# The opening of a two-block model kernel: products of zeros ahead, the meta tokens turned and normed in one batch, the first weight unit in two halves

## The chip, the cores and the metric

One NeuronCore of one Trainium2 chip runs the whole kernel. The metric is device time in microseconds of one execution; lower is better. The kernel before took 826.54 us (median of three runs, 826.33 to 826.83).

## What is computed

Two transformer-like blocks are applied to x (256 tokens by 1024). The first block puts 16 meta tokens ahead of x, which makes 272 rows, and begins with an RMS norm and a projection:

```python
def rmsnorm(x, g):
    x32 = x.astype(jnp.float32)
    y = x32 * lax.rsqrt(jnp.mean(x32 * x32, axis=-1, keepdims=True) + EPS)
    return (y * g.astype(jnp.float32)).astype(x.dtype)
...
    meta = jnp.broadcast_to(meta_tokens[None].astype(x.dtype), (b, N_META, D_MODEL))
    h = jnp.concatenate([meta, x, jnp.zeros((b, l_pad - l, D_MODEL), x.dtype)], axis=1)
    for i in range(DEPTH):
        a = rmsnorm(h, norm1[i])
        proj = a @ w_in[i]
```

After the projection come a pooling mixer, two kinds of attention, an output projection and a feed-forward layer. The second block is feed-forward, a mixer of convolution and mLSTM, feed-forward. Everything is float32. The change touches only the norm ahead of the first projection and that projection's first two column tiles.

## The kernel before

All five engines run programs of their own, joined by semaphores; the order on each engine is the order in which the code is written. Weights come in 129 units of 128 x 2048 float32 (1 MB each: 256 output columns of a 1024-row matrix). They go through three slots `raw[0..2]`. Each unit is split in two parts, `whi` (rounded to the fast matmul format) and `wlo` (the rest), and each activation likewise: the tile `xa` holds, for each of `KT = 8` tiles of 128 rows of the transposed activations, 272 high columns and then 272 low ones. A column tile of a projection is then `whi*hi + whi*lo + wlo*hi` over 8 row tiles, 24 products of 272 columns, into one bank of `ps`. ACT makes `whi` (line 608), DVE makes `wlo` (line 911); SyncE (SP) loads unit n+3 into a slot when `lo_ready` says that the slot's unit has been split (line 560).

The opening is special. SP issues x (two tiles of 128 tokens), `ident`, the meta tokens `xm`, `vecs` (gains), unit 0, `small`, unit 1, constants, unit 2. ACT squares and sums each tile of x and makes the reciprocal root (`root`, lines 646 and 648). DVE makes `diag`, the identity scaled by each token's root (line 963). PE then turns x: a float32 product of a 128 x 128 piece of x with `diag` gives the transposed and normed piece (`turn_first`, recorded as line 1325, the line of the helper `mm`, as almost every matmul is). For the second token tile it also turns the meta tokens with `diag_m`, one small product for each of the 8 row tiles. Each of these float32 matmuls leaves two records on PE. ACT takes each turned row tile out of its bank with the gain (`xa` high part, line 706), DVE makes the low part (line 984). DVE also splits unit 0 itself (lines 973 and 978). Then PE computes column tile 0, column tile 1, the forget gates (`small_product`, 24 products of 272 columns) and column tile 2:

```python
pe.wait_ge(diag_ready, 1)
for kt in range(KT):
    turn_first(0, kt)
pe.wait_ge(diag_ready, 3)
for kt in range(KT):
    turn_first(1, kt)
    mm(ps[:, kt, 0:META], xm[:, kt * P:(kt + 1) * P], diag_m, True, True).then_inc(norm_turned, 1)
```

Of the kernel before, what the change touches and what calls it, by code (L numbers as in the profile page):

```python
# [37 lines left out]
P = 128  # L38
# [223 lines left out]
def build_blocks(nc, x_in, meta_in, wstream, ident_in, vecs_in, small_in, const_in, rows_in, out):  # L262
    with ExitStack() as ctx:
# [49 lines left out]
        diag_m = carve(at, META)[0:META, :]  # L313

# [92 lines left out]
        meta_squared = sem("meta_squared")  # L407
        diag_ready = sem("diag_ready")
# [105 lines left out]

        def in_place(what, s, j):
# [79 lines left out]
        def _(act):  # L595
# [54 lines left out]
            def hi_of(k, gain, tiles):  # L650

                for kt in tiles:
                    act.wait_ge(norm_turned, KT + 4 * k + turn_group(kt) + 1)
# [54 lines left out]
            split(1, 1, 0)  # L708

            act.wait_ge(small_landed, 16)  # L710
            nc.scalar.activation(small_hi[:], small[:, 0:W_POOL], ACT.Copy).then_inc(small_hi_ready, 1)

# [186 lines left out]
        def _(dve):  # L899
# [57 lines left out]
            nc.vector.memset(vn[0][:, 0, :], 0.0)  # L957
            nc.vector.memset(vn[1][:, 2, :], 0.0)
            dve.wait_ge(ident_landed, 16)

            def diagonal(tt):
                dve.wait_ge(root_ready, tt + 1)
                nc.vector.tensor_scalar(diag[:, tt, :], ident[:], stat[:, 20 + tt:21 + tt], None, ALU.mult).then_inc(diag_ready, 1)

            diagonal(0)
# [3 lines left out]
            diagonal(1)  # L969
            dve.wait_ge(root_ready, 3)  # L970
            nc.vector.tensor_scalar(diag_m, ident[0:META, 0:META], stat[0:META, 32:33], None, ALU.mult).then_inc(diag_ready, 1)
            dve.wait_ge(landed[0], 16)
# [854 lines left out]
```

## Time and profile before

| | |
|---|---|
| median of three runs | 826.54 us |
| the profiled execution | 826.49 us |
| its span in the trace | 824.7 us |
| PE busy | 806.6 us (98%) |
| DVE busy | 538.0 us (65%) |
| ACT busy | 427.5 us (52%) |
| first PE instruction | 6.37 us |
| first column tile product | 17.43 us |
| forget gates' last product, next tile's first | 28.06 us |
| last PE product ends | 819.3 us |

Times in the trace count from the start of the span; the profiled execution took 1.79 us more than its span, and stands within 0.05 us of the median. "Clock" is the TensorE clock that was granted, 1.00 for 2.4 GHz and 0.50 for 1.2 GHz. A busy PE in these rows is not PE at its peak: the ends of matmuls are modelled, so durations overlap, and the distance from one start to the next is the better price.

### The profile page before, as it was taken

Reading aid. Unit: us, or ns where it says so; the run is one execution under the profiler, and the core shown is the slowest. Engines: PE = TensorE matmul, PEld = TensorE weight load, DVE = VectorE, ACT = ScalarE, POOL = GpSimd, SP = SyncE. Lnnn points to the kernel's source line nnn. Section 1 sums busy time; section 2 is a strip of 40 time slices with the busy share of each in tenths; the row PEclk is TensorE's granted clock in tenths of the full one; section 3 lists DMA queues with packets and bytes.
Section 4 is the critical chain, followed back from the end, with each engine's and each line's share of the span. In section 5 each row is a group of like instructions: output and inputs, shape, how many; then the busy total and the mean of one; then the engine's idle time right before and its main releaser. Section 6 shows DMA issues by size and latency. Waiting matters only on the chain.

```text
span 824.7 us, 12339 instructions
## 1 busy us (share of the span) xinstructions
PE 806.6 (98%) x4807; PEld 708.4 (86%) x4807; DVE 538.0 (65%) x633; ACT 427.5 (52%) x553; POOL 19.7 (2%) x24
## 2 busy tenths in 40 slices
PE   6999999999999999999999999999999999999997
PEld 6989988988888888988888887999987888888886
DVE  5675645865666666875666566865878775666565
ACT  5456555644444447754444447535366744444444
POOL 0000000000000000000000000001240000000000
PEclk8999999999999999999999999999999999999999
DMA  6632123554455453555455454433344555455521
GB/s 261 251 134 103 52 106 149 205 204 180 179 201 197 168 194 153 212 222 185 178 197 202 176 182 163 159 145 121 106 151 178 204 204 200 172 187 203 191 114 51
DMA packets 20654, 141.07 MB, mean 171 GB/s; under 512 B 2433, under 2 KB 2689, under 8 KB 4113
## 3 DMA queue, kind: packets, MB, share of 16 engines
q1 hardware_dynamic: 20048, 138.56, 45.3%
q0 software_dynamic: 576, 2.10, 0.7%
q8 instruction: 21, 0.34, 0.2%
q14 instruction: 9, 0.07, 0.0%
HBM read 139.60 MB, written 1.05 MB: 171 GB/s over the span
## 4 chain that ended last, share of the span: by engine, by line
PE 88%; DVE 5%; ACT 3%; issue 1%; POOL 1%; DMA 1%; DVEq 0%; SPq 0%; ACTq 0%
PE ps L1325 87%; DVE wlo L911 2%; ACT whi L608 1%; PE ps L1331 1%; DMA ident<-ident_in 1%; DVE arena L1292 0%; DVE x L1090 0%; ACT squared L623 0%; DVE xa L922 0%; POOL arena L591 0%; PE ps L1526 0%; DVE arena L1302 0%; ACT arena L879 0%; POOL arena L586 0%; DVE arena L1254 0%
## 5 line engine op out<-in xcount | busy, mean ns | idle before, releaser
L1325 PE MATMUL ps<-xa,whi 128*128 128x512 f32 (+2 forms) x1808 | 503.1, 346 | 0.8 <-DVE ytmp L1262 0.8
L1325 PE MATMUL ps<-xa,wlo 128*128 128x256 f32 (+1 forms) x1408 | 394.4, 282 | 0.0
L1325 PEld LDWEIGHTS ps<-xa,whi 128*128 128x128 f32 x1808 | 314.1, 189 | 45.5 <-issue 3.0
L911 DVE TENSOR_TENSOR wlo<-raw,whi 128x2048 fp32r<-128x2048 f32 x128 | 294.2, 2298 | 83.3 <-ACT whi L608 83.2
L1325 PEld LDWEIGHTS ps<-xa,wlo 128*128 128x128 f32 x1408 | 266.1, 189 | 1.1
L608 ACT ACTIVATE whi<-raw 128x2048 fp32r<-128x2048 f32 x128 | 244.2, 1908 | 12.1 <-PE ps L1325 11.9
L1325 PE MATMUL ps<-whi,hhi 128*128 128x512 f32 x240 | 93.8, 391 | 0.0
L1325 PE MATMUL ps<-whi,hlo 128*128 128x512 f32 x240 | 93.7, 390 | 0.0
L1325 PE MATMUL ps<-wlo,hhi 128*128 128x512 f32 x240 | 93.5, 390 | 0.0
L794 ACT ACTIVATE hhi<-arena 128x512 fp32r<-128x512 f32 x30 | 19.0, 633 | 89.0 <-PE ps L1325 82.5
L780 ACT ACTIVATE arena<-ps 128x512 f32<-128x512 f32 x33 | 19.7, 596 | 87.5 <-PE ps L1325 87.2
L1325 PE MATMUL ps<-whi,ya 128*128 128x512 f32 x176 | 56.8, 397 | 1.6 <-DVE arena L1254 1.6
L788 ACT ACTIVATE arena<-ps 128x512 f32<-128x512 f32 x33 | 19.7, 596 | 73.1 <-PE ps L1325 73.1
L1325 PEld LDWEIGHTS ps<-whi,hlo 128*128 128x128 f32 x240 | 45.1, 188 | 9.8
L1325 PEld LDWEIGHTS ps<-whi,hhi 128*128 128x128 f32 x240 | 45.1, 188 | 9.6
L1325 PEld LDWEIGHTS ps<-wlo,hhi 128*128 128x128 f32 x240 | 45.1, 188 | 8.5
L1132 DVE TENSOR_TENSOR arena<-ps,arena 128x512 f32<-128x512 f32 x33 | 22.8, 691 | 41.6 <-ACT arena L780 41.6
L1141 DVE TENSOR_TENSOR arena<-ps,arena 128x512 f32<-128x512 f32 x33 | 22.8, 690 | 38.7 <-ACT arena L788 38.6
L1153 DVE TENSOR_TENSOR hlo<-arena,hhi 128x512 fp32r<-128x512 f32 x30 | 20.8, 693 | 38.4 <-ACT hhi L794 38.4
L1325 PEld LDWEIGHTS ps<-whi,ya 128*128 128x128 f32 x176 | 33.0, 188 | 8.5 <-DVE arena L1254 1.8
L1325 PE MATMUL ps<-wlo,ya 128*128 128x512 f32 x88 | 34.5, 392 | 0.0
L1325 PE MATMUL ps<-arena 128*64 128x256 f32 (+9 forms) x180 | 25.5, 337 | 0.8 <-DVE arena L1023 0.5
(190 smaller groups left out, 524.1 us busy)
## 6 DMA issues: line engine op xcount, KB each, us to landing
raw<-wstream SPq DMA_DIRECT2D x129, 1024.0 KB, 4.8
gain_row<-rows_in POOLq DMA_DIRECT2D x4, 512.0 KB, 3.8
x<-x_in SPq DMA_DIRECT2D x2, 512.0 KB, 3.8
out<-x SPq DMA_DIRECT2D x4, 256.0 KB, 2.1
xg<-const_in SPq DMA_DIRECT2D x1, 840.0 KB, 9.3
small<-small_in SPq DMA_DIRECT2D x1, 152.0 KB, 5.7
ident<-ident_in SPq DMA_DIRECT2D x1, 64.0 KB, 4.3
arena<-meta_in SPq DMA_DIRECT2D x1, 64.0 KB, 4.2
```

The source lines that it names most:

```text
L608: nc.scalar.activation(whi[slot][:], raw[slot][:], ACT.Copy).then_inc(hi_ready, 1)
L780: nc.scalar.activation(silu, products(4)[1], ACT.Copy).then_inc(gate_lo_out, 1)
L788: nc.scalar.activation(up_sum, products(6)[1], ACT.Copy).then_inc(up_lo_out, 1)
L794: nc.scalar.activation(ya[:, 0:2, 0:SEQ] if last else hhi[:], hact, ACT.Copy).then_inc(hhi_done, 1)
L911: nc.vector.tensor_tensor(wlo[slot][:], raw[slot][:], whi[slot][:].bitcast(F32), ALU.subtract).then_inc(lo_ready, 1)
L1132: nc.vector.tensor_tensor(silu, products(4)[0], silu, ALU.add).then_inc(gate_out, 1)
L1141: nc.vector.tensor_tensor(up_sum, products(6)[0], up_sum, ALU.add).then_inc(up_out, 1)
L1153: nc.vector.tensor_tensor(lo, hact, hi.bitcast(F32), ALU.subtract).then_inc(hlo_done, 1)
L1325: return nc.tensor.matmul(o, lhsT, rhs, start=start, stop=stop, skip_group_check=True)
L1331: ins = nc.tensor.transpose(turn_place(k, kt)[:, tt * P:(tt + 1) * P], x[:, tt, kt * P:(kt + 1) * P], ident[:])
```

## The change

- PE first does 12 float32 products of a zeroed tile (part of `vn[0]`, which DVE now zeroes as its second instruction) into a bank that is overwritten later.
- The meta tokens are turned as they are, by 8 PE transposes (line 1514 of the new kernel), before x. DVE multiplies the gain in for all of them at once. Their root is spread over all partitions by one small product (`ones_first` by `diag_m`), and three DVE instructions write the meta columns of `xa`. The 8 small products with `diag_m` are gone.
- x is turned into banks 3 to 6, two row tiles to a bank, and `norm_turned` counts pairs. The high and low parts of `xa` are written for x's 256 columns alone.
- The scaled identities `diag` are made by ACT, each right behind its tile's root, no longer by DVE.
- Unit 0 comes in two DMAs and is split in halves (row tiles 0 to 3, then 4 to 7). The first two column tiles are computed together by `first_unit`, in the order in which the parts become ready: all products with high activations first, those with low ones last. The 48 products are the same.
- SP issues the meta tokens ahead of `ident`, and unit 2 ahead of the constants. ACT and DVE do `small_hi` and `small_lo` ahead of the split of unit 1.

The core of the diff, with new semaphores and the carving of tiles left out:

```diff
@@ block.sync
+            sp.dma_start(xm, meta_in).then_inc(meta_landed, 16)
             sp.dma_start(ident[:], ident_in).then_inc(ident_landed, 16)
-            sp.dma_start(xm, meta_in).then_inc(meta_landed, 16)
             sp.dma_start(vecs[:], vecs_in).then_inc(vecs_landed, 16)
-            sp.dma_start(raw[0][:], wstream[0]).then_inc(landed[0], 16)
+            sp.dma_start(raw[0][:, 0:UNIT // 2], wstream[0, :, 0:UNIT // 2]).then_inc(half_landed, 16)
+            sp.dma_start(raw[0][:, UNIT // 2:UNIT], wstream[0, :, UNIT // 2:UNIT]).then_inc(landed[0], 16)
             sp.dma_start(small[:], small_in).then_inc(small_landed, 16)
             sp.dma_start(raw[1][:], wstream[1]).then_inc(landed[1], 16)
+            sp.dma_start(raw[2][:], wstream[2]).then_inc(landed[2], 16)
             sp.dma_start(const_raw, const_in).then_inc(const_landed, 16)
-            sp.dma_start(raw[2][:], wstream[2]).then_inc(landed[2], 16)
@@ block.scalar
                 root(1, tt, False)
+                act.wait_ge(root_ready, tt + 1)
+                act.wait_ge(ident_landed, 16)
+                nc.scalar.activation(diag[:, tt, :], ident[:], ACT.Copy, scale=stat[:, 20 + tt:21 + tt]).then_inc(diag_ready, 1)
...
             for kt in range(KT):
-                act.wait_ge(norm_turned, kt + 1)
-                nc.scalar.activation(xa[:, kt, 0:TOK], ps[:, kt, 0:TOK], ACT.Copy,
+                act.wait_ge(norm_turned, kt // 2 + 1)
+                nc.scalar.activation(xa[:, kt, META:TOK], first_turn_place(kt), ACT.Copy,
                                      scale=vec("norm1", kt)).then_inc(xa_hi_ready, 1)
@@ block.vector
             nc.vector.memset(eps[:], EPS).then_inc(eps_set, 1)
+            nc.vector.memset(vn[0][:, 0, :], 0.0).then_inc(zeros_set, 1)
+            nc.vector.memset(ones_first, 1.0).then_inc(ones_set, 1)
...
+            dve.wait_ge(meta_turned, 1)
+            dve.wait_ge(vecs_landed, 16)
+            norm1 = vec("norm1", 0, KT).unsqueeze(2).broadcast_to([P, KT, META])
+            nc.vector.tensor_tensor(meta_gained, ps[:, 7, 0:KT * META].rearrange("p (k m) -> p k m", k=KT), norm1, ALU.mult)
+            def first_hi_part(n):
+
+                part = slice(n * UNIT // 2, (n + 1) * UNIT // 2)
+                dve.wait_ge(landed[0] if n else half_landed, 16)
+                nc.vector.tensor_copy(whi[0][:, part], raw[0][:, part]).then_inc(first_hi, 1)
+
+            def first_lo_part(n):
+                part = slice(n * UNIT // 2, (n + 1) * UNIT // 2)
+                dve.wait_ge(first_hi, n + 1)
+                nc.vector.tensor_tensor(wlo[0][:, part], raw[0][:, part], whi[0][:, part].bitcast(F32),
+                                        ALU.subtract).then_inc(lo_ready if n else half_ready, 1)
+
+            first_hi_part(0)
+            first_lo_part(0)
+            dve.wait_ge(ident_landed, 16)
             dve.wait_ge(root_ready, 3)
             nc.vector.tensor_scalar(diag_m, ident[0:META, 0:META], stat[0:META, 32:33], None, ALU.mult).then_inc(diag_ready, 1)
...
+            first_hi_part(1)
+            dve.wait_ge(meta_spread, 1)
+            meta_rstd = ps[:, 2, 0:META].unsqueeze(1).broadcast_to([P, KT, META])
+            nc.vector.tensor_tensor(xa[:, :, 0:META], meta_gained, meta_rstd, ALU.mult).then_inc(xa_meta_ready, 1)
+            link(nc.vector.tensor_tensor(meta_scaled, meta_gained, meta_rstd, ALU.mult))
+            nc.vector.tensor_tensor(xa[:, :, TOK:TOK + META], meta_scaled, xa[:, :, 0:META].bitcast(F32),
+                                    ALU.subtract).then_inc(xa_meta_ready, 1)
+            first_lo_part(1)
             for kt in range(KT):
-                dve.wait_ge(xa_hi_ready, kt + 1)
-                nc.vector.scalar_tensor_tensor(xa[:, kt, TOK:2 * TOK], ps[:, kt, 0:TOK], vec("norm1", kt),
-                                               xa[:, kt, 0:TOK].bitcast(F32), ALU.mult,
+                dve.wait_ge(xa_hi_ready, kt // 2 * 2 + 2)
+                nc.vector.scalar_tensor_tensor(xa[:, kt, TOK + META:2 * TOK], first_turn_place(kt), vec("norm1", kt),
+                                               xa[:, kt, META:TOK].bitcast(F32), ALU.mult,
                                                ALU.subtract).then_inc(xa_ready, 1)
@@ block.tensor
+            def first_unit():
+
+                def product(kt, a, part, lo, stop=False):
+                    w = slice(kt * 256 + a * P, kt * 256 + (a + 1) * P)
+                    return mm(ps[:, a, 0:TOK], part[0][:, w], xa[:, kt, lo * TOK:(lo + 1) * TOK], kt == 0 and part is whi and not lo, stop)
+
+                pe.wait_ge(xa_meta_ready, 1)
+                pe.wait_ge(half_ready, 1)
+                for kt in range(KT // 2):
+                    pe.wait_ge(xa_hi_ready, kt + 1)
+                    for part in (whi, wlo):
+                        for a in range(2):
+                            product(kt, a, part, 0)
+                pe.wait_ge(first_hi, 2)
+                for kt in range(KT // 2, KT):
+                    pe.wait_ge(xa_hi_ready, kt + 1)
+                    for a in range(2):
+                        product(kt, a, whi, 0)
+                pe.wait_ge(lo_ready, 1)
+                for kt in range(KT // 2, KT):
+                    for a in range(2):
+                        product(kt, a, wlo, 0)
+                pe.wait_ge(xa_meta_ready, 2)
+                for kt in range(KT - 1):
+                    pe.wait_ge(xa_ready, kt + 1)
+                    for a in range(2):
+                        product(kt, a, whi, 1)
+                pe.wait_ge(xa_ready, KT)
+                product(KT - 1, 0, whi, 1, True).then_inc(even_full, 1)
+                product(KT - 1, 1, whi, 1, True).then_inc(unit_used, 1)
+
+            pe.wait_ge(zeros_set, 1)
+            for _ in range(12):
+                mm(ps[:, 0, 0:P], vn[0][:, 0, 0:P], vn[0][:, 0, P:2 * P], True, True)
+            pe.wait_ge(meta_landed, 16)
+            pe.wait_ge(ident_landed, 16)
+            for kt in range(KT):
+                ins = nc.tensor.transpose(ps[:, 7, kt * META:(kt + 1) * META], xm[:, kt * P:(kt + 1) * P], ident[0:META, 0:META])
+            ins.then_inc(meta_turned, 1)
             pe.wait_ge(diag_ready, 1)
+            turn_first(0, range(KT))
+            pe.wait_ge(diag_ready, 2)
+            turn_first(1, range(KT // 2))
+            pe.wait_ge(ones_set, 1)
             pe.wait_ge(diag_ready, 3)
+            mm(ps[:, 2, 0:META], ones_first, diag_m, True, True).then_inc(meta_spread, 1)
+            turn_first(1, range(KT // 2, KT))
```

The order that this gives on PE at the start of the program, up to the first products with weights. `arena` is the tile in which the zeros, the meta tokens, `ones_first` and `diag_m` lie. Before:

```order
L1325 MATMUL ps<-diag,x 128x128 [waits diag_ready]
L1325 MATMUL ps<-diag,x 128x128 x7
L1325 MATMUL ps<-diag,x 128x128 [waits diag_ready]
L1325 MATMUL ps<-arena 128x16
L1325 MATMUL ps<-diag,x 128x128
L1325 MATMUL ps<-arena 128x16
```

and now:

```order
L1352 MATMUL ps<-arena 128x128 [waits zeros_set]
L1352 MATMUL ps<-arena 128x128 x11
L1514 MATMUL ps<-ident,arena 128x16 [waits ident_landed,meta_landed]
L1514 MATMUL ps<-ident,arena 128x16 x7
L1352 MATMUL ps<-diag,x 128x128 [waits diag_ready]
L1352 MATMUL ps<-diag,x 128x128 x7
L1352 MATMUL ps<-diag,x 128x128 [waits diag_ready]
L1352 MATMUL ps<-diag,x 128x128 x3
L1352 MATMUL ps<-arena 128x16 [waits diag_ready,ones_set]
L1352 MATMUL ps<-diag,x 128x128 x4
L1352 MATMUL ps<-xa,whi 128x272 [waits xa_hi_ready,first_half_unit_ready,xa_meta_columns_ready]
```

The pairs of a turn and a small meta product (eight of them before) are gone; 12 products of zeros and 8 transposes stand ahead of the turns, and one small product between them.

DVE at the start of the program, behind its memsets, before:

```order
L963 TENSOR_SCALAR diag<-ident,stat 128x128 [waits root_ready,ident_landed]
L967 SCALAR_TENSOR_TENSOR arena,stat<-arena 16x1024 [waits meta_landed]
L963 TENSOR_SCALAR diag<-ident,stat 128x128 [waits root_ready]
L971 TENSOR_SCALAR arena<-ident,stat 16x16 [waits root_ready]
L973 CAST whi<-raw 128x2048 [waits unit_landed0]
L978 TENSOR_TENSOR wlo<-raw,whi 128x8x128 [waits dve_step]
L984 SCALAR_TENSOR_TENSOR xa<-ps,vecs,xa 128x272 [waits xa_hi_ready,vecs_landed]
```

and now:

```order
L978 SCALAR_TENSOR_TENSOR arena,stat<-arena 16x1024 [waits meta_landed]
L983 TENSOR_TENSOR arena<-ps,vecs 128x128 [waits vecs_landed,meta_turned]
L989 CAST whi<-raw 128x1024 [waits first_half_unit_landed]
L994 TENSOR_TENSOR wlo<-raw,whi 128x1024 [waits first_unit_hi_ready]
L1001 TENSOR_SCALAR arena<-ident,stat 16x16 [waits root_ready,ident_landed]
L989 CAST whi<-raw 128x1024 [waits unit_landed0]
L1005 TENSOR_TENSOR xa<-arena,ps 128x8x16 [waits meta_rstd_spread]
L1006 TENSOR_TENSOR arena<-arena,ps 128x128
L1007 TENSOR_TENSOR xa<-arena,xa 128x8x16 [waits dve_step]
L994 TENSOR_TENSOR wlo<-raw,whi 128x1024 [waits first_unit_hi_ready]
L1012 SCALAR_TENSOR_TENSOR xa<-ps,vecs,xa 128x256 [waits xa_hi_ready] x8
```

The two `diag` are off DVE, and between the meta tokens' sum and the low parts of `xa` stand four new small instructions and both halves of unit 0's split; before, the second half of the split stood behind the low parts.

## Rows read from the trace of the kernel before

**Rows 1.** The page: PE's busy time, share of the span, instructions; granted clock by 40ths.

```profile
PE 806.6 (98%) x4807; PEld 708.4 (86%) x4807; DVE 538.0 (65%) x633; ACT 427.5 (52%) x553; POOL 19.7 (2%) x24
...
PEclk8999999999999999999999999999999999999999
```

**Rows 2.** The chain that ended last, opening: start us, us, what.

```profile
1.66 4.34 DMA ident<-ident_in
...
6.03 0.30 DVE diag L963
...
6.37 23.75 PE ps L1325 x136
```

**Rows 3.** Busy time by stretch: length, busy (instructions) per engine, clock, DMA share, GB/s.

```profile
0.00:6.37 6.37, 0.00 (x1) 0.00 (x1) 1.82 (x6) 3.57 (x6) 0.18 (x4) 1.00 0.75 264
6.37:10.50 4.13, 4.13 (x18) 3.91 (x18) 3.26 (x6) 1.46 (x6) 0.00 (x0) 1.00 1.03 417
10.50:13.95 3.45, 3.45 (x20) 2.82 (x20) 2.58 (x5) 1.97 (x5) 0.00 (x0) 1.00 1.00 416
13.95:17.43 3.48, 3.48 (x12) 2.69 (x13) 1.77 (x4) 1.44 (x3) 0.00 (x0) 0.51 0.38 158
17.43:20.78 3.35, 3.35 (x16) 3.35 (x16) 2.56 (x3) 3.24 (x4) 0.00 (x0) 0.50 0.00 0
25.07:28.06 2.99, 2.99 (x26) 2.12 (x24) 0.44 (x1) 0.00 (x0) 0.67 (x1) 1.00 1.02 411
631.76:635.17 3.41, 2.28 (x15) 1.46 (x13) 3.41 (x6) 1.56 (x7) 0.62 (x1) 1.00 0.00 0
819.30:824.70 5.40, 0.02 (x1) 0.00 (x0) 2.91 (x5) 1.28 (x4) 0.00 (x0) 0.84 0.52 194
```

**Rows 4.** PE in order of time: start us, us, line, operation, shapes, count.

```profile
6.37 4.21 PE L1325 MATMUL ps<-diag,x 128*128 128x128 f32 x18 [6.37 <-DVE diag L963]
...
10.87 0.49 PE L1325 MATMUL ps<-diag,x 128*128 128x128 f32 x2
...
11.61 0.49 PE L1325 MATMUL ps<-diag,x 128*128 128x128 f32 x2
...
14.91 0.80 PE L1325 MATMUL ps<-diag,x 128*128 128x128 f32 x2
15.63 0.60 PE L1325 MATMUL ps<-arena 16*128 16x16 f32 x2
...
18.05 0.43 PE L1325 MATMUL ps<-xa,wlo 128*128 128x272 f32 x1
...
18.73 0.43 PE L1325 MATMUL ps<-xa,wlo 128*128 128x272 f32 x1
...
33.99 0.31 PE L1481 MATMUL ps<-ident,arena 6*128 6x6 f32 x3
```

**Rows 5.** DVE in order of time, same columns.

```profile
1.28 0.38 DVE L956 MEMSET arena<- 128x384 f32 x1
...
6.40 1.21 DVE L967 SCALAR_TENSOR_TENSOR arena<-arena 16x1024 f32<-16x1024 f32 x1
...
7.55 0.27 DVE L963 TENSOR_SCALAR diag<-ident,stat 128x128 f32<-128x128 f32 x1
...
8.85 1.23 DVE L973 CAST whi<-raw 128x2048 fp32r<-128x2048 f32 x1 [0.41 <-DMA raw<-wstream]
10.11 1.23 DVE L978 TENSOR_TENSOR wlo<-raw,whi 128x1024 fp32r<-128x1024 f32 x1
11.64 1.10 DVE L984 SCALAR_TENSOR_TENSOR xa<-ps,vecs,xa 128x272 fp32r<-128x272 f32 x2 [0.30 <-ACT xa L706]
```

**Rows 6.** ACT in order of time, same columns.

```profile
5.68 1.06 ACT L618 ACTIVATE squared<-x 128x1024 f32<-128x1024 f32 x1
...
7.19 0.20 ACT L648 ACTIVATE stat<-stat 128x1 f32<-128x1 f32 x1
...
11.04 0.49 ACT L706 ACTIVATE xa<-ps,vecs 128x272 fp32r<-128x272 f32 x1 [2.86 <-PE ps L1325]
```

More of the change, by code:

```diff
@@ L313, in build_blocks @@
         diag_m = carve(at, META)[0:META, :]
+        meta_gained = carve(at, KT, META)
+        meta_scaled = carve(at, KT, META)
+        ones_first = carve(at, P)[0:META, :]
         at = [0]
@@ L407, in build_blocks @@
         meta_squared = sem("meta_squared")
+        zeros_set = sem("zeros_set")
+        ones_set = sem("ones_set")
+        half_landed = sem("first_half_unit_landed")
+        first_hi = sem("first_unit_hi_ready")
+        meta_turned = sem("meta_turned")
+        meta_spread = sem("meta_rstd_spread")
+        xa_meta_ready = sem("xa_meta_columns_ready")
         diag_ready = sem("diag_ready")
@@ L513, in wait_taken, with first_turn_place @@
                 engine.wait_ge(m_taken[n % 2], n // 2 + 1)
+        def first_turn_place(kt):
+            return ps[:, 3 + kt // 2, kt % 2 * SEQ:(kt % 2 + 1) * SEQ]
         def in_place(what, s, j):
@@ L973, in _ @@
-            link(nc.vector.tensor_copy(whi[0][:], raw[0][:]))
-            def rest_of_first(a):
-                part = lambda w: w.rearrange("p (k a n) -> p k a n", k=KT, a=2)[:, :, a, :]
-                return nc.vector.tensor_tensor(part(wlo[0][:]), part(raw[0][:]), part(whi[0][:].bitcast(F32)), ALU.subtract)
-            rest_of_first(0).then_inc(half_ready, 1)
-            dve.wait_ge(vecs_landed, 16)
+            first_hi_part(1)
+            dve.wait_ge(meta_spread, 1)
+            meta_rstd = ps[:, 2, 0:META].unsqueeze(1).broadcast_to([P, KT, META])
@@ L988, in _ @@
-            split(1, 1)
             dve.wait_ge(small_hi_ready, 1)
@@ L991, in _ @@
                                     ALU.subtract).then_inc(small_lo_ready, 1)
+            split(1, 1)
             for kind, i in FIRST:
@@ L1348, in spread_rstd, with columns_tile @@
                 ins.then_inc(rstd_spread, 1)
-            def columns_tile(o, slot, a, n, first_wait=None, skip=0):
+            def columns_tile(o, slot, a, n, skip=0):
                 for kt in range(KT):
-                    if first_wait is not None:
-                        pe.wait_ge(xa_ready, first_wait + kt + 1)
                     w = slice(kt * 256 + a * P, kt * 256 + (a + 1) * P)
@@ L1441, in small_product, with turn_first @@
                 return ins
-            def turn_first(tt, kt):
-                return mm(ps[:, kt, META + tt * P:META + (tt + 1) * P], x[:, tt, kt * P:(kt + 1) * P], diag[:, tt, :], True, True)
+            def turn_first(tt, tiles):
+                for kt in tiles:
+                    ins = mm(first_turn_place(kt)[:, tt * P:(tt + 1) * P], x[:, tt, kt * P:(kt + 1) * P], diag[:, tt, :], True, True)
+                    if tt and kt % 2:
+                        ins.then_inc(norm_turned, 1)
+            def first_unit():
[26 more added lines that the diff above has]
+                product(KT - 1, 1, whi, 1, True).then_inc(unit_used, 1)
@@ L1447, in _ @@
+            pe.wait_ge(zeros_set, 1)
[6 more added lines that the diff above has]
+            ins.then_inc(meta_turned, 1)
             pe.wait_ge(diag_ready, 1)
-            for kt in range(KT):
-                turn_first(0, kt)
+            turn_first(0, range(KT))
@@ L1450, in _ @@
+            pe.wait_ge(diag_ready, 2)
+            turn_first(1, range(KT // 2))
+            pe.wait_ge(ones_set, 1)
             pe.wait_ge(diag_ready, 3)
-            for kt in range(KT):
-                turn_first(1, kt)
-                mm(ps[:, kt, 0:META], xm[:, kt * P:(kt + 1) * P], diag_m, True, True).then_inc(norm_turned, 1)
+            mm(ps[:, 2, 0:META], ones_first, diag_m, True, True).then_inc(meta_spread, 1)
+            turn_first(1, range(KT // 2, KT))
             for kind, i in FIRST:
@@ L1462, in _ @@
                     if i == 0:
-                        pe.wait_ge(half_ready, 1)
-                    if i == 1:
-                        pe.wait_ge(xa_ready, KT)
-                        pe.wait_ge(lo_ready, 1)
+                        first_unit()
                     if i >= 2:
@@ L1469, in _ @@
                         wait_tiles(pe, i - 2)
-                    skip = META if query else 0
-                    columns_tile(ps[:, i % 2, skip:TOK], n % SLOTS, i % 2, TOK, 0 if i == 0 else None,
-                                 skip).then_inc(unit_used if i % 2 else even_full, 1)
+                        skip = META if query else 0
+                        columns_tile(ps[:, i % 2, skip:TOK], n % SLOTS, i % 2, TOK,
+                                     skip).then_inc(unit_used if i % 2 else even_full, 1)
                 if kind == "gates":
```

15 lines of the change are left out of this document (3 added, 12 removed).

## The prediction

> **What bounds the kernel now.** I read the page first: PE is busy 98% of the span, and the granted clock is 1.00 in every slice but the first, whose digit is 8 [rows 1]. From the first matmul on, the kernel is one long PE program. The chain that ended last, read second, says how that program gets its start: the identity's DMA (4.34 us from its issue at 1.66), DVE's `diag`, and from 6.37 on PE [rows 2]. So a microsecond taken out of PE's opening is a microsecond off the end, as long as nothing else becomes late, and the next view to read is the opening cut into stretches.
>
> There the reader sees two things [rows 3]. PE has nothing at all to do for 6.37 us. And the clock, which is 1.00 for the first 7.6 us of PE's work, is at half from about 14.0 (mean 0.51 over 13.95 to 17.43) to about 20.8. It falls in the turning of x and comes back 3.4 us after the products with weights began at 17.43. I take 28.06, where the gates end, as the finish line: up to there everything is what the change rearranges, and behind it PE's order is as before.
>
> PE's prices are distances between starts [rows 4]. Nine turns of x take 4.21 us at the full clock, 0.468 us each. A turn with its meta product takes 0.74 (10.87 to 11.61), so the meta product is 0.27. At half clock a turn is 0.72 (14.91 to 15.63). Three products of 272 columns take 0.68 at half clock (18.05 to 18.73), 0.227 each; at the full clock the gates' 24 take 2.99 [rows 3], 0.125 each. Three small transposes take 0.31 [rows 4], 0.103 each.
>
> **The change part by part, with the clock kept at full.** All of PE's list is summed.
>
> The zeros. DVE's second memset now frees PE. The memset of 384 columns takes 0.38, and the one in second place was over just before 1.28 [rows 5]; with a hop of 0.04 as from `diag` at 6.33 to PE at 6.37 [rows 2] PE starts at 1.33. The zero products have the shape of a turn, so 12 x 0.468 = 5.62, end 6.95. Bounds: that shape at half clock is 0.72, which would be 8.64 (a rival below); nothing makes it shorter. The inputs are there before that: `ident` landed at 6.00 when it was issued at 1.66 [rows 2], now it is one issue behind the meta tokens, which I put at about 0.5 us more. The zeros therefore end some 0.4 us after PE could have gone on; that is in the sum.
>
> The 8 transposes: 0.82, end 7.8. Bounds: 0.103 each, or 0.27 each as the meta product, 2.2 in all; a single 16-column pass is nearest to the row of transposes. That leaves +1.3 for the range.
>
> The turns. `diag` for tile 0 is now ACT's. Tile 0's root was used by DVE at 6.03, ACT's copy must also await `ident`, say 6.5, and 128 x 128 took DVE 0.27 [rows 5]: ready at about 6.8, before 7.8. Tile 1's square then starts about 1.1 later than its 5.68. From there to the root took 1.71 (5.68 to 7.39) [rows 6]; plus 0.3 for the copy, ready at 8.8. PE asks for it after 8 turns, at 11.5. So moving `diag` costs nothing; its cover is 2.7 us. Twelve turns are 5.62, end 13.4. The spreading product is at most 0.27, end 13.7. Its `diag_m` comes behind DVE's first half split, which I put at 10.4, also covered. Four turns more, 1.87: 15.6. Before, the turning ended at 17.43.
>
> The first unit is 48 products as before: 48 x 0.125 = 6.0, end 21.6, and the gates 2.99, end 24.5. That needs every operand in time. ACT's high parts take 0.49 each [rows 6]; the pairs of tiles are turned at 12.5, 13.4, 14.6 and 15.6, so the last high part is there at 16.6, and PE reaches row tile 7 at 18.5. DVE is the tight engine. From the spread at 13.8 it does three small instructions, at 0.27 each as its 128 x 128 one [rows 5] (I can't price reads that repeat a column; 0.55, the price of a 128 x 272 low part, is the other bound), to 14.7, then half a split, 1.23, to 15.9, then 8 low parts at 0.55 (1.10 for two), to 20.3. PE wants the last low part for its last pair, at 21.3. The slack is 1.0 us, 0.2 with the dear price. So the new order costs nothing, and if that cover went it would cost what it overruns. The low parts must stand behind the split, since PE takes the wlo products first.
>
> What is queued behind. `small_lo` is there at 20.7, before 21.6. DVE's split of unit 1 follows, at most 2.5 (twice the half unit's 1.23), 23.2, and PE wants it at 24.5: slack 1.3. The gates' row of small DVE work starts 3 us earlier than before or waits for the split of unit 2; PE wants its result two column tiles after the gates, where the transposes stood at 33.99 against a gates' end of 28.06 [rows 4], so there are nearly 6 us. On SP, unit 0 is one issue more and the constants go behind unit 2, with PE wanting them even later; the first reload of a slot waits for `lo_ready` 1, at 15.9 where unit 0's last split was later before, so the stream only gains.
>
> The sum: 28.06 - 24.5 = 3.5 us less. Of this, half clock is what goes away in the larger part: if before had kept its clock, its turning and first unit would have been about 3 us shorter; the rest, about 0.6, is the seven meta products fewer, less the transposes and the zeros' overrun.
>
> **Will the clock be kept?** This decides. What the rows show is odd: 6.37 us of idle PE, then 7.6 us at full clock, then the fall in the midst of PE's unbroken work [rows 3]. At the other end the clock falls too: PE's last product ends at 819.3, and the mean of 0.84 over the last 5.40 us means 1.7 us at half, so it fell 3.7 us after the work ended [rows 3]. So idle time brings a fall, with a delay. Were the thin turns to blame, stretches as thin should fall too; in 631.76 to 635.17 PE is busy 2.28 of 3.41 us, partly with single transposes, and the clock stays 1.00 [rows 3]. I read the fall at 14.0 as the late answer to the empty opening, or to the opening and the turns together. With zeros from 1.33 on PE is never empty for over 1.4 us. That speaks for the full clock. Against it: zeros are as thin as turns, and no row shows 12 us of that work without a break.
>
> The Trainium skill (TensorE: Matmul & The Clock Gate, Part 1) says that half clock is the idle default, and activity releases it. By that rule the zeros would start at 1.2 GHz. The turns after 6.37 idle us ran at 0.468 against 0.72 at half [rows 4]: the trace does not agree for this opening. By the rule the sum would be the last rival's, by the row 823.0.
>
> **The rivals.**
>
> 1. The fall comes as before, at 14.0 to 20.8, whatever PE did (0.19). At 14.0 some 3.4 turns are left, at 0.72: 16.4. Products at 0.227 to 20.8 are 19; 29 more at 0.125 are 3.6: 24.4; the gates 27.4. Gain 0.7: 825.8, within 0.2%.
> 2. The other side: the fall follows PE's first instruction by the same 7.6 us, because the work is thin (0.11). It would be at 9.0. From 7.8 to 9.0 2.5 turns are done, 13.5 are left, 9.7 us and 0.4 for the spread: 19.1. The clock comes back 3.4 us behind the first product as before, at 22.5, with 15 done; 33 are left, 4.1: 26.6; gates 29.6. That is +1.5: 828.0. It decides as soon as more than 8 turns are at half: (3.5 - 15 x 0.102) / 0.25. The Trainium skill (same page, Part 4: PE-mode transpose) says that transposes don't count as busy; here they are only 0.8 us.
> 3. A new wait: DVE's chain is dearer than I put it and PE waits for low parts (0.06). With the bound of 0.55 for the small instructions and 0.3 of gaps more it overruns by 0.1 to 1.0, 823.1 to 824.0. With the dear transposes too, 825.
> 4. The clock is at half already for the zeros (0.03): 12 x 0.72 ends at 10.0, the transposes at 11.2, 16 turns and the spread at 23.1, 15 products to 26.5, 33 more to 30.6, gates 33.6: +5.5, 832.
>
> **How the numbers follow.** Clock kept and no new wait: 0.61, 826.49 - 3.5 = 823.0. The profiled execution stands at the median, so no correction. Its own range is 822.3 to 824.3: down 0.7 if the last turns overlap better with the first products or the small waits after 28.06 shrink, up 1.3 for dear transposes. The range for 8 in 10 must take in rival 1: 822.2 to 826.2; it leaves out rivals 2 and 4, 0.14, and some tails. What a measurement can tell from no change is about 0.2%, 1.65 us, so faster is below 824.9: 0.61 and 0.05 from rival 3, 0.66. Same: rival 1, and a part of rival 2 in which the fall comes only a little early, 0.22. Slower: 0.12.
>
> **What would show it right or wrong.** Right: PE starts at 1.3 to 1.4; 24 records of zeros to about 7.0; transposes under 1 us; turns at 0.47 throughout; products from 15.6; clock 1.00 in every stretch to 28; the gates' end near 24.5; DVE's last low part about a microsecond ahead of PE's last pair; the rest of PE's program as long as before. Wrong if a stretch ahead of the gates shows 0.50, if PE's idle time names DVE's `xa` or `wlo`, or if the 3.5 us at the gates' end are not there at the span's end because a load or a split later in the first block has become the thing waited for.

## The result, and the profile after

The changed kernel took 819.53 us (median of six runs, 819.23 to 819.70) against 826.52 (826.33 to 826.83): ratio 0.991, 95% interval 0.9896 to 0.9924, 7.0 us less, clear of the spread of either kernel. The forecast was 823.0 with a range of 822.2 to 826.2. The direction held; the size did not, and the range missed. The profiled execution took 819.65 us with a span of 817.5, 7.2 less than before.

The page of the kernel after, its rows on PE's busy time and on the granted clock:

```profile
PE 803.4 (98%) x4825; PEld 706.4 (86%) x4825; DVE 537.6 (66%) x637; ACT 427.6 (52%) x555; POOL 19.7 (2%) x24
PEclk9999999999999999999999999999999999999999
```

PE in order of time, from its first instruction to column tile 2 (the last row, the first with 256 moving columns); `L1514` is the transposes, `x24` on `diag,x` is twelve turns of x, two records each:

```profile
1.35 4.49 PE L1352 MATMUL ps<-arena 128*128 128x128 f32 x24 [1.35 <-DVE arena L972]
6.54 0.63 PE L1514 MATMUL ps<-ident,arena 16*128 16x16 f32 x8 [0.70 <-DMA ident<-ident_in]
7.11 3.03 PE L1352 MATMUL ps<-diag,x 128*128 128x128 f32 x24
10.54 0.36 PE L1352 MATMUL ps<-arena 16*128 16x16 f32 x2 [0.40 <-DVE arena L1001]
10.83 1.16 PE L1352 MATMUL ps<-diag,x 128*128 128x128 f32 x8
11.74 0.49 PE L1352 MATMUL ps<-xa,whi 128*128 128x272 f32 x2
...
17.84 0.41 PE L1352 MATMUL ps<-xa,small_hi 128*6 128x272 f32 x2
...
20.84 0.40 PE L1352 MATMUL ps<-xa,whi 128*128 128x256 f32 x2
```

The gates end at 20.84, where they ended at 28.06: 7.22 us, all of the difference of the spans (824.7 - 817.5 = 7.2). Nothing is given back or won later. The row that the prediction has wrong is the third: 12 turns of x in 3.03 us, 0.252 each, where [rows 4] has 9 in 4.21, 0.468 each, under a recorded clock of 1.00 in both. The zeros, the same shape, took 4.49 and not 5.62. (These are lengths of rows, up to the modelled end of the last record. From start to start the nine turns before are 4.14 us, 0.460 each.)

Why, is seen in the weight loads, which the prediction didn't look at. Groups of weight loads (PEld) in the kernel before, in 6.4 to 10 and, below the dots, in 10.9 to 13.9 us; columns are busy us, mean ns, idle before:

```profile
L1325 PEld LDWEIGHTS ps<-diag,x 128*128 128x128 f32 x18 | 3.9, 331 | 6.4 <-DVE diag L963 6.4
...
L1325 PEld LDWEIGHTS ps<-diag,x 128*128 128x128 f32 x9 | 1.4, 187 | 0.1
```

The same view of the kernel after, in 1.36 to 3.9 and in 7.2 to 9.8 us:

```profile
L1352 PEld LDWEIGHTS ps<-arena 128*128 128x128 f32 x13 | 2.8, 329 | 1.3 <-DVE arena L972 1.3
...
L1352 PEld LDWEIGHTS ps<-diag,x 128*128 128x128 f32 x24 | 2.8, 191 | 0.0
```

The same load takes 330 ns or 190 ns, and the two values go with half and full clock wherever the record has a change: in 17.5 to 20.7 of the kernel before, at a recorded 0.50, the loads' mean is 326, and in 21 to 24.9, at 1.00, it is 191. So the recorded 1.00 of an opening stretch, before the first recorded change, says nothing there. The kernel before worked at 1.2 GHz from 6.37 to about 10.5, at 2.4 from there to 14.0, and at 1.2 again to 20.8. The kernel after works at 1.2 GHz through its first 14 records of zeros (0.21 us from start to start, 0.11 later) and is at 2.4 from about 4.5 on, up to the end of PE's work. Its turns never meet half clock.

In the busy time by stretch of the kernel after, the same shows as a count of PE's records in the first brackets: 13 in 2.85 us, then 13 in 1.64 (a record over the edge counts in both), all under a clock of "1.00":

```profile
1.35:4.20 2.85, 2.85 (x13) 2.85 (x14) 1.16 (x4) 0.85 (x2) 0.00 (x0) 1.00 0.86 321
4.20:5.84 1.64, 1.64 (x13) 1.45 (x11) 0.00 (x0) 1.46 (x4) 0.00 (x0) 1.00 1.06 307
```

DVE in the kernel after: `diag_m` (line 1001) late at 10.17, then the second half's parts and all 8 low parts by 16.0:

```profile
10.17 0.22 DVE L1001 TENSOR_SCALAR arena<-ident,stat 16x16 f32<-16x16 f32 x1
10.31 0.67 DVE L989 CAST whi<-raw 128x1024 fp32r<-128x1024 f32 x1
10.93 0.29 DVE L1005 TENSOR_TENSOR xa<-arena,ps 128x128 fp32r<-128x128 f32 x1
...
11.66 1.22 DVE L994 TENSOR_TENSOR wlo<-raw,whi 128x1024 fp32r<-128x1024 f32 x1
12.80 3.22 DVE L1012 SCALAR_TENSOR_TENSOR xa<-ps,vecs,xa 128x256 fp32r<-128x256 f32 x8
```

The chain that ended last shows what `diag_m` hangs on. The load of the first half unit, DVE's split of it and `diag_m` behind that release PE at 10.54:

```profile
3.06 5.22 DMA raw<-wstream
...
8.30 0.70 DVE whi L989
...
10.17 0.23 DVE arena L1001
...
10.54 3.48 PE ps L1352 x26
```

So in the kernel after the opening is paced by this load, no longer by the identity: PE was through with twelve turns at 10.14 and could have come 0.4 us later without loss.

### The profile page after: what moved, and what is told of

The parts are those of the page before. It is cut to its first block, busy times and chain, and to the rows that moved or that the text cites. A ratio compares the mean times of both kernels' runs of the same rounds, so it can differ in the third digit from the quotient of the medians.

```text
span 817.5 us, 12387 instructions
## 1 busy us (share of the span) xinstructions
PE 803.4 (98%) x4825; PEld 706.4 (86%) x4825; DVE 537.6 (66%) x637; ACT 427.6 (52%) x555; POOL 19.7 (2%) x24
## 4 chain that ended last, share of the span: by engine, by line
PE 88%; DVE 6%; ACT 3%; issue 1%; POOL 1%; DMA 1%; SPq 0%; DVEq 0%; ACTq 0%
PE ps L1352 86%; DVE wlo L928 2%; ACT whi L623 1%; PE ps L1358 1%; DMA raw<-wstream 1%; DVE arena L1319 0%; DVE x L1117 0%; ACT squared L638 0%; DVE xa L939 0%; POOL arena L606 0%; PE ps L1593 0%; DVE arena L1329 0%; ACT arena L896 0%; POOL arena L601 0%; DVE arena L1281 0%
## 5 line engine op out<-in xcount | busy, mean ns | idle before, releaser
L1180 DVE TENSOR_TENSOR hlo<-arena,hhi 128x512 fp32r<-128x512 f32 x30 | 20.8, 693 | 38.3 <-ACT hhi L811 38.3
L1352 PE MATMUL ps<-arena 128*64 128x256 f32 (+10 forms) x190 | 26.5, 342 | 2.5 <-DVE arena L972 1.3
## 6 DMA issues: line engine op xcount, KB each, us to landing
xg<-const_in SPq DMA_DIRECT2D x1, 840.0 KB, 11.5
```

The costliest lines, as they stand in the source:

```text
L1180: nc.vector.tensor_tensor(lo, hact, hi.bitcast(F32), ALU.subtract).then_inc(hlo_done, 1)
L1352: return nc.tensor.matmul(o, lhsT, rhs, start=start, stop=stop, skip_group_check=True)
```

## The experiments

Three theories went in. A: PE's first microseconds of work run at 1.2 GHz whatever the record says, and the zeros take these on themselves; thin work causes the later fall. B: the gain is all from reordering (no alternation of 16-row and 128-row stationary operands, halves of the unit), the zeros do nothing. C, the prediction's own: the fall at 14.0 is the late answer to the empty opening. The runs were made on three chips, on which the kernel before had medians of 827.32 (first four runs), 826.87 (the next four) and 826.57 (the last three, with the kernel after at 819.77); elsewhere the kernel after stands at its 819.53. "Gates' end" is the start of column tile 2 in the profiled execution: 28.06 before, 20.84 after.

### The kernel after without zeros

```diff
-            pe.wait_ge(zeros_set, 1)
-            for _ in range(12):
-                mm(ps[:, 0, 0:P], vn[0][:, 0, 0:P], vn[0][:, 0, P:2 * P], True, True)
```

> The kernel after without its 12 products of zeros; nothing else changes. Theory A (the first microseconds of PE's work run at 1.2 GHz whatever the recorded clock says, and the zeros take these on themselves): PE starts at about 6.5 with the transposes at half clock, its turns take 0.43 until about 10.5 and 0.25 from there, weight loads have a mean near 330 ns at first and near 190 ns later, the products start near 13.0 instead of 11.74, and the whole is 1.2 to 1.6 us longer: 820.9. Theory B (the gain is from the reordering alone, the zeros do nothing): 819.5, turns at 0.25 from the first. Theory C (the fall at 14.0 in the kernel before is the late answer to the idle opening): as A, and the clock falls again near 14, so 3 us more: 823 to 824.

Measured: 822.04 (821.72 to 822.23), gates' end 23.48. PE in order of time:

```profile
6.51 1.00 PE L1511 MATMUL ps<-ident,arena 16*128 16x16 f32 x8 [6.51 <-DMA ident<-ident_in]
7.44 5.49 PE L1352 MATMUL ps<-diag,x 128*128 128x128 f32 x24
12.86 0.60 PE L1352 MATMUL ps<-arena 16*128 16x16 f32 x2
13.39 1.24 PE L1352 MATMUL ps<-diag,x 128*128 128x128 f32 x8
14.39 0.49 PE L1352 MATMUL ps<-xa,whi 128*128 128x272 f32 x2
```

The 12 turns take 5.49 us where they took 3.03, all at half clock (24 loads, mean 331 ns). The zeros are worth 2.5 us (2.64 at the gates' end). B falls. A has the direction, but its 820.9 was too low: here the clock came up only near 13.5, 7 us behind PE's first work, where the kernel before had it after 4 and the kernel after after 3. C falls as well: with the opening idle for 6.5 us the clock, once up, stayed up; the record has 1.00 from there on. The other three executions had the same mean clock as this one, 0.999, so they had no such fall either (with its fall of 6.8 us the kernel before has 0.995).

### The kernel before with zeros

```diff
             nc.vector.memset(eps[:], EPS).then_inc(eps_set, 1)
+            nc.vector.memset(vn[0][:, 0, :], 0.0).then_inc(zeros_set, 1)
...
+            pe.wait_ge(zeros_set, 1)
+            for _ in range(12):
+                mm(ps[:, 0, 0:P], vn[0][:, 0, 0:P], vn[0][:, 0, P:2 * P], True, True)
             pe.wait_ge(diag_ready, 1)
```

> The kernel before with the 12 products of zeros ahead and the memset that they need; nothing else. Theory A with thin work as the cause of the fall: the first tile's turns take 0.25, and the clock falls in the stretch of pairs of a turn and a meta product (0.74 a pair at full clock), earlier than 14.0; little is gained: 825.5 to 826.5. Theory C (idle opening as the cause of the fall): no fall at all, pairs at 0.74 from 8.5 to 14.4, gates end near 23.4, 821.9. Theory B: 826.5.

Measured: 825.31 (823.48 to 827.18; ratio to before 0.9971, interval 0.9957 to 0.9985), gates' end 26.56. Busy time by stretch: the pairs at full clock, the pairs at half, the first products at half:

```profile
9.07:12.36 3.29, 3.29 (x19) 2.66 (x18) 3.25 (x5) 1.95 (x4) 0.00 (x0) 0.98 1.01 420
12.36:16.14 3.78, 3.78 (x13) 2.99 (x12) 2.19 (x5) 1.46 (x3) 0.00 (x0) 0.50 0.83 345
16.14:19.03 2.89, 2.89 (x13) 2.89 (x13) 2.10 (x3) 2.78 (x4) 0.00 (x0) 0.50 0.00 0
```

PE now works from 1.35, and the clock falls all the same, at 12.3, in the pairs of a turn and a small meta product that began at 9.07. This is the second leg against C: an idle opening without a fall above, a filled one with a fall here. The pairs at full clock start 0.74 apart (9.07, 9.81, 10.55, 11.29), as in [rows 4]; so a pair costs 0.74 where the turn alone is 0.25. The median lies just under A's range. The zeros alone bring 1.50 us in the profiled executions (2.0 between the medians on that chip, 827.32 and 825.31); the clock is at half for 6.7 us behind the fall (12.3 to 19.0), as long as before.

### The kernel before with the meta products last

```diff
             for kt in range(KT):
                 turn_first(1, kt)
+            for kt in range(KT):
                 mm(ps[:, kt, 0:META], xm[:, kt * P:(kt + 1) * P], diag_m, True, True).then_inc(norm_turned, 1)
```

> The kernel before with PE doing all 16 turns of x first and then the 8 meta products in a row, no zeros. Theory A: half clock from 6.37 to about 10.5 (turns 0.43), then 7 turns at 0.25 to about 12.3, meta products to about 14; no long thin stretch, so the clock either doesn't fall or falls for less time; first unit paced by the low parts of xa; 823.6. Theory B (alternating stationary operands of 128 and 16 rows is what costs, 0.24 a pair beyond the two alone): the same direction, but a fall of the clock near 14.0 as before and 825.0. Theory C: fall at 14.0 to 20.8 as before, 825.0 too.

Measured: 822.68 (822.12 to 824.09), gates' end 25.61. The median is nearest to A's time. The stretches of the profiled execution, the slowest of the five, are not A's: turns and meta products, each alone, then two stretches of products:

```profile
6.49:13.09 6.60, 6.60 (x33) 6.48 (x33) 4.10 (x6) 1.50 (x6) 0.00 (x0) 1.00 1.02 419
13.09:14.97 1.88, 1.88 (x17) 1.85 (x16) 0.79 (x2) 1.39 (x4) 0.00 (x0) 1.00 1.01 422
14.97:15.83 0.86, 0.86 (x7) 0.86 (x7) 0.86 (x4) 0.86 (x4) 0.00 (x0) 1.00 0.51 210
15.83:19.20 3.37, 3.37 (x18) 3.37 (x17) 3.37 (x7) 3.37 (x6) 0.00 (x0) 0.50 0.00 0
```

The 16 turns are at half clock until about 12.3 (loads of 331 ns to 11.5, 220 in 12.5 to 13.3), and the clock falls at 15.9, 0.9 us behind 1.88 us of meta products in a row. The other four executions (822.12 to 822.87) had a mean clock of 0.999 against this one's 0.997, so they had no recorded fall of this length. But the 8 meta products cost 0.235 each when they stand together at full clock, and the turns 0.25: the alternation adds 0.74 - 0.49 = 0.25 a pair, 2 us for 8 pairs. That part of B is right.

### Both edits on the kernel before

> Both edits on the kernel before: 12 products of zeros, and the meta products behind all turns. Theory A: turns at 0.25 throughout, x turned by about 10.5, meta products by about 12.5, clock at full all the time, first unit in its old order paced by DVE's low parts: gates end near 22.7, 821.1. If the sum of the gains of the two single edits is less than this one's, thin work and cold start act together. Theory B: as the run with the meta products last alone.

Measured: 821.10 (820.75 to 822.42), gates' end 22.25. Busy time by stretch, turns, meta products, products and gates:

```profile
6.35:10.44 4.09, 4.03 (x32) 3.72 (x33) 3.16 (x6) 1.55 (x6) 0.00 (x0) 1.00 1.01 409
10.44:12.32 1.88, 1.88 (x17) 1.85 (x16) 1.73 (x3) 1.39 (x4) 0.00 (x0) 1.00 1.01 420
12.32:22.25 9.93, 9.36 (x74) 8.25 (x74) 8.70 (x12) 5.97 (x9) 0.68 (x1) 1.00 0.80 310
```

The time is A's. There is no fall, and all turns are at full clock. In the profiled executions the single edits gave 1.50 and 2.45, together 5.81, but the 2.45 is from the slowest of its five executions. Between medians the single edits gave 2.0 and 4.6 and both 6.2, which is no more than the sum. So it is not shown that the two need each other. Four fifths of the change (5.81 of 7.22 at the gates' end) are had with the few lines of these two edits. The prices found here do not add up to the change either: zeros, alternation, fall and the order below overlap.

### Six products of zeros, and 24

```diff
-            for _ in range(12):
+            for _ in range(6):
```

> The kernel after with 6 products of zeros instead of 12: they end near 4.0, and PE is idle from there to about 6.5. Theory A (PE must have worked for some time before the clock comes up, and nothing else counts): the clock is up from about 4.2 only if the rise needs no more work than this; then the turns still take 0.25 and the time is 819.5. If six are too few, turns start at 0.43 and it is as without zeros, 822.0. I think the second likelier.

> The kernel after with 24 products of zeros. At full clock each costs 0.25, so they end near 8.8, 2.3 us after PE could have gone on, and everything behind is that much later: 821.8, unless the clock's rise is uncertain with 12 and sure with 24.

Six: 820.84 (820.75 to 822.38), gates' end 22.08. PE was idle 2.30 us after them, and the turns were at half clock until about 10.4. Three executions lie at 820.8 and two at 822.3, which is the time without zeros. 24: 822.03 (821.06 to 822.50), gates' end 23.61. That is near the expected 821.8, but not by its prices: the zeros ended at 9.8 and not at 8.8, since the clock came up at about 7.4 only, 6 us behind the first of them; weight loads of this run in 1.4 to 7.2 us:

```profile
L1352 PEld LDWEIGHTS ps<-arena 128*128 128x128 f32 x28 | 6.0, 331 | 1.4 <-DVE arena L972 1.4
```

So 12 is the best of 0, 6, 12 and 24. Six are too few here, though in most executions not worth nothing as I had expected; 24 push the gates' end back by 2.8. The rise came 3 us behind the first zeros in the kernel after and 6 us here, though PE did the same products without a break up to both.

### The old order of the first unit's products

These lines replace the first two waits of `first_unit`, and a `return` behind them leaves out the new order.

```diff
+                pe.wait_ge(xa_meta_ready, 2)
+                pe.wait_ge(lo_ready, 1)
+                for a in range(2):
+                    for kt in range(KT):
+                        if a == 0:
+                            pe.wait_ge(xa_ready, kt + 1)
+                        product(kt, a, whi, 0)
+                        product(kt, a, whi, 1)
+                        ins = product(kt, a, wlo, 0, kt == KT - 1)
+                    ins.then_inc(unit_used if a else even_full, 1)
```

> The kernel after with the first unit's 48 products in the order of before (column tile 0 whole, then column tile 1; in each row tile high, low, wlo), behind the whole split of unit 0. If the new order matters once the clock is full, PE waits for DVE's split at 12.8 and then for low parts at 0.40 each: column tile 0 from about 13.3 to 16.4, column tile 1 to 19.4, gates to 22.4, 1.6 us longer: 821.1. If the gain is from the clock and the turning alone: 819.5.

Measured: 821.50 (821.14 to 823.20), gates' end 24.08. PE's waits in 0 to 24 us, with total, count, longest:

```profile
PE ps L1352 <- DVE xa L1012: 1.4, 1, 1.4
```

The new order matters: PE waits 1.4 us for the first low part. In the profiled execution this gap was followed by a fall of the clock at 13.3, which made it 3.2 in all; the three shortest of the five runs (821.14 to 821.50) show 1.6 to 2.0, near the 1.6 expected of the wait. That is the worth of the order beside DVE's new order of work, in which the low parts stand behind the whole split. The prediction had priced the new order at nothing: no wait of the old order shows in the kernel before, whose first product came at 17.43.

### Three attempts at a better version

Identity and meta tokens issued between the two tiles of x; `diag_m` ahead of the first half's wlo; the three meta instructions ahead of the second half's split:

```diff
-            for tt in range(TT):
-                sp.dma_start(x[:, tt, :], x_in[tt * P:(tt + 1) * P, :]).then_inc(x_landed[tt], 16)
-            sp.dma_start(xm, meta_in).then_inc(meta_landed, 16)
+            sp.dma_start(x[:, 0, :], x_in[0:P, :]).then_inc(x_landed[0], 16)
             sp.dma_start(ident[:], ident_in).then_inc(ident_landed, 16)
+            sp.dma_start(xm, meta_in).then_inc(meta_landed, 16)
+            sp.dma_start(x[:, 1, :], x_in[P:2 * P, :]).then_inc(x_landed[1], 16)
```

> A version meant to beat the kernel after: the identity and the meta tokens are issued between the two tiles of x, so that ACT and PE don't wait 0.7 for the identity; DVE makes diag_m ahead of the first half's wlo, and the three meta instructions ahead of the second half's split. Turning starts near 6.4 instead of 7.1, no wait of 0.40 for diag_m, products from about 11.0, gates end near 20.0 instead of 20.84: 818.7. If x's second tile comes later than 6.1, half of that is lost.

Measured: 819.66 (819.08 to 820.03), gates' end 20.82: nothing against the kernel after, as far as two chips can be compared. Turning began at 6.42 as expected, PE waited 0.23 for the second `diag`, and the first half unit came later. DVE's waits in 0 to 12 us:

```profile
DVE whi L989 <- DMA raw<-wstream: 2.5, 1, 2.5
```

DVE's rounding of that half, with `diag_m` queued behind it, starts at 9.50 and not at 8.30, and PE waits 0.62 for `diag_m`.

The spreading product behind six turns of the second tile instead of four:

> The kernel after with the spreading product behind six turns of the second tile instead of four. PE waited 0.40 for diag_m at 10.14 (ready at 10.4); two turns of 0.25 cover that, so the products start 0.3 earlier where the clock is up by then: 0.3 less than the kernel after, to be seen in the trace more than in the medians.

The DVE order alone, with the loads as in the kernel after:

```diff
             first_hi_part(0)
-            first_lo_part(0)
             dve.wait_ge(ident_landed, 16)
             dve.wait_ge(root_ready, 3)
             nc.vector.tensor_scalar(diag_m, ident[0:META, 0:META], stat[0:META, 32:33], None, ALU.mult).then_inc(diag_ready, 1)
-            first_hi_part(1)
+            first_lo_part(0)
             dve.wait_ge(meta_spread, 1)
...
+            first_hi_part(1)
             first_lo_part(1)
```

> The kernel after with DVE's order changed in the opening: diag_m ahead of the first half's wlo, and the three meta instructions ahead of the second half's split. The loads are as in the kernel after. PE's wait of 0.40 goes; products from about 11.4, first unit's end 17.45 instead of 17.84: 0.35 less than the kernel after, if DVE's last low part (about 16.6) is still ahead of PE's last pair (17.2).

And the kernel after once more beside them:

> The kernel after unchanged, beside the two others on the same chip, and to see how much of a run's time hangs on the moment at which the clock comes up. Theory A: the moment varies from execution to execution (2.9 to over 6 us behind PE's first product in the runs so far), in the kernel after it is covered mostly by the zeros, so its executions lie within about 1 us of each other and those of the kernel before within 4 or 5.

On the same chip: the kernel after 819.77 (819.54 to 819.90), the spread later 819.47 (five executions in 819.32 to 819.58, a sixth at 901.05 with a mean granted clock of 0.83, which I leave unexplained), the DVE order 819.36 (819.03 to 819.45). The last has a median 0.4 us below the kernel after's, and on this chip none of its executions overlaps one of that kernel's (three of that kernel's six on another chip do, 819.23 to 819.44): it is the best version found. The two medians are what was expected, 0.3 and 0.35 less. In the trace of the DVE order PE has no wait left between the zeros and the gates, though the clock was at half through all of its zeros, which ran 5.40 us:

```profile
1.36 5.40 PE L1352 MATMUL ps<-arena 128*128 128x128 f32 x24 [1.36 <-DVE arena L972]
6.68 0.67 PE L1514 MATMUL ps<-ident,arena 16*128 16x16 f32 x8
7.28 2.94 PE L1352 MATMUL ps<-diag,x 128*128 128x128 f32 x24
10.16 0.39 PE L1352 MATMUL ps<-arena 16*128 16x16 f32 x2
10.48 1.16 PE L1352 MATMUL ps<-diag,x 128*128 128x128 f32 x8
11.39 0.49 PE L1352 MATMUL ps<-xa,whi 128*128 128x272 f32 x2
```

The kernel after in the run beside it, the same program as the one profiled first:

```profile
1.35 5.49 PE L1352 MATMUL ps<-arena 128*128 128x128 f32 x24 [1.35 <-DVE arena L972]
6.77 0.98 PE L1514 MATMUL ps<-ident,arena 16*128 16x16 f32 x8
7.68 2.94 PE L1352 MATMUL ps<-diag,x 128*128 128x128 f32 x24
10.56 0.39 PE L1352 MATMUL ps<-arena 16*128 16x16 f32 x2
...
11.79 0.49 PE L1352 MATMUL ps<-xa,whi 128*128 128x272 f32 x2
```

This shows two things. The clock came up at about 7.5 here and at 4.5 in the first profile of the same program, and the gates end at 20.89 against 20.84: 3 us more of half clock cost 0.05, because the zeros and the waits for the identity and `diag_m` took them in. And the traces do not show that DVE's order is what wins the 0.4. Here PE has no wait for `diag_m` either, and from the first turn to the first product it takes 4.11 us, as in the DVE order (7.28 to 11.39); the 0.40 between their gates' ends (20.89 and 20.49) is the turns' earlier start. The wait does show where the clock was up sooner: 0.40 in the kernel after, 0.46 in the run with the old order, whose clock came up at 6.5 as in the DVE order. With the spread later the gates end at 20.80, 0.09 sooner, so its 0.3 is in the medians and not in the traces.

The spread of the executions was as expected: 0.36 us in the kernel after, 4.1 (824.62 to 828.73) in the kernel before on that chip.

## Why the prediction was wrong

**The step that failed** is the price list: "Nine turns of x take 4.21 us at the full clock, 0.468 us each." They were at half clock. The full-clock price is 0.252, and 16 x (0.468 - 0.252) = 3.5 us is nearly the whole of the miss: the products with weights began at 11.74 where the sum had 15.6. The zeros were priced alike, with the remark that "nothing makes it shorter"; the full clock does. The other terms nearly cancel. Zeros and transposes ended at 7.11, not at 7.8 (4.49 and 0.57 of work, with 0.70 of waiting for the identity, which I had put at 6.5 and which came then); the spread cost 0.29 as priced, and 0.40 of waiting for `diag_m`. That wait was in my own numbers: `diag_m` "at 10.4" was called covered only because PE was to reach it at 13.4. Turns that were too dear hid it.

**The sign of the error could have been seen.** The Trainium skill (TensorE: Matmul & The Clock Gate, Part 1) says that an idle engine starts at half clock and activity releases it. The prediction set this against the recorded 1.00 of [rows 3] and the 0.468 of [rows 4] and let the record win. But 0.468 against 0.72 compared two different rhythms: a turn within a run of turns, and a turn between two small products. Compared like with like, a pair goes from 0.74 to 1.26 when the clock falls, and a turn alone from 0.25 to 0.43. The weight loads in the trace (331 and 187 ns, above) decide for the page: the trace agrees with it.

**"By the rule the sum would be the last rival's"** (832) was wrong too. It let the half clock last until the first products; with 12 zeros it ended earlier, after 3 to 6 us in these runs. And it priced zeros and turns at 0.72, where they take 0.43 at half clock.

**That the clock would be kept, 0.61,** came out, but by luck, since the reason didn't: the fall was not the late answer to the empty opening. With zeros the kernel before had its fall at 12.3; without zeros the kernel after had none. Every fall seen in an opening came in or just behind a stretch of small meta products or of idle PE at full clock (12.3, 14.0 and 15.9 in or behind meta products, 13.3 after 1.4 us with PE nearly idle). The changed kernel took the fall away by something other than its zeros; that this is the 8 meta products that it has less fits the places of the falls, but is not shown by a run that changes nothing else. What in such work brings the fall stays open: the same meta products in a row, 1.88 us of them, were followed by a fall in the profiled execution without zeros and not in the one with zeros.

**The fall is not in every execution of the kernel before.** In 11 of the 39 executions beside these runs its mean granted clock was 0.999 or 1.000 and not 0.995 as in the profiled one, so their record has no fall of 6.8 us; yet they are the 11 longest (828.59 to 830.54). The four shortest (824.50 to 825.16) have 0.997. An estimate that fits: the clock did not come up at 10.5 at all, and the 4.7 pairs up to 14.0 took 1.26 each in place of 0.74, 2.4 us more. No trace of such an execution was kept, so this is not shown.

**The remark in the rivals' favour,** that zeros are as thin as turns, was harmless: 24 zeros and turns up to 14.5 showed no fall.

**Rival 3, DVE's chain,** was rightly small: the three meta instructions took 0.29, 0.28 and 0.29, the low parts 0.40 from start to start and not 0.55, and the last was written at 16.0, where PE took it for its last pair at about 17.6. PE never waited for it. The terms of the first unit (6.10 against 6.0) and the gates (3.00 against 2.99) held, and so did "behind it PE's order is as before": 7.22 at the gates, 7.2 at the end.

**What the new order of the first unit is worth** was priced at nothing, and here the prediction left something out: with turns at 0.25 the old order waits 1.4 us for the first low part. The order is worth 1.6 to 2.0 us.

## What to carry to other kernels

A price from PE's opening belongs to a clock, and the record of the clock begins with its first change: check it by the mean of a weight load of a known shape against a later stretch (here 330 or 190 ns) before multiplying. Fill PE's idle wait for the first inputs with work on a zeroed tile, as much as ends when the inputs land, so that half clock is spent on nothing. And gather small products into one transposed batch instead of setting them between large ones: here that was worth the alternation (0.25 us a pair at full clock) and, as is likely but not shown by itself, the fall of the clock behind it.

## What the runs showed of the hardware that was not expected

- The time from PE's first work to full clock varied between executions of one program and between kernels: about 3 us and 6 us in the two traces of the kernel after, 4 in the kernel before, 6 with 24 zeros, 7 without zeros, and 9 with six zeros and 2.30 us of idle PE behind them. The kernel before, which works on its inputs in that time, spread over 824.5 to 829.9 in the runs on one chip; the executions of the kernel after lay within 0.36 us on one chip and 0.47 on another.
- Alternating float32 products with a 128-row and a 16-row stationary operand cost 0.74 us a pair at full clock, where apart they cost 0.25 and 0.235.
- Moving 128 KB of small loads between two tiles of x moved the landing of the next half unit from 8.3 to 9.5, although the bytes ahead of it were the same (one trace; in the others of the changed kernel where DVE waited for it, it was there between 8.0 and 8.5).
